# Stick-breaking attention in a two-block kernel: the masks of a head by one product in the streamed type

## What was changed

The mask constant and the identity are copied once, by ScalarE, into tiles of the streamed type, in an early slot of the first block. A head's two mask products become one of 256 columns: its moving operand is the mask tile read twice, and its output is blocks 0 and 2 of the logits. The plain fp32 masks move into space that the first block fills later. TensorE waits once, before the first head, for the copies.

```diff
--- before.py
+++ after.py
@@ -204,11 +204,10 @@
         WL = sb("WL", [P, RING, CHUNK_KT, NT], F32R)
         junk = sb("junk", [P, NT])
         ident = sb("ident", [P, P])
-        tri_le = sb("tri_le", [P, P])
-        tri_gt = sb("tri_gt", [P, P])
         neg_tri = sb("neg_tri", [P, P])
         neg_ones = sb("neg_ones", [P, P])
-        neg_mask = sb("neg_mask", [P, P])
+        ident_r = sb("ident_r", [P, P], F32R)
+        mask_r = sb("mask_r", [P, P], F32R)
         smean = sb("smean", [P, TB])
         sroot = sb("sroot", [P, TB])
         inv = sb("inv", [P, 7, TB])
@@ -225,6 +224,9 @@
         LA = sb("LA", [P, TB, GLA_KW], at=late_b)
         wgu = sb("wgu", [RANK, GLA_KW], at=late_b + 4096)
         bgb = sb("bgb", [P, GLA_KW], at=late_b + 6144)
+        tri_le = sb("tri_le", [P, P], at=late_a + 9216)
+        tri_gt = sb("tri_gt", [P, P], at=late_a + 9728)
+        neg_mask = sb("neg_mask", [P, P], at=late_b + 9216)
         WG = sb("WG", [P, KT, RANK], at=late_b + 8192)
 
         BIAS = sb("BIAS", [P, HEADS, 3 * P], at=o1)
@@ -353,6 +355,7 @@
 
             return lambda n: (x_scaled, first + n + 1)
 
+        masks_r = sem("masks_r")
         m_ready = sem("m_ready")
         weighted, scaled_act, scaled_dve = sem("weighted"), sem("scaled_act"), sem("scaled_dve")
         inv_both, gnw_in = sem("inv_both"), sem("gnw_in")
@@ -916,8 +919,8 @@
                           start=True, stop=False, skip_group_check=True)
                 pe.matmul(z[:, T:3 * P], QKB[half(h), h // 2, 1, P:T], QKB[half(h), h // 2, 0, P:T],
                           start=False, stop=False, skip_group_check=True)
-                pe.matmul(z[:, 0:P], ident[:], neg_mask[:], start=False, stop=False, skip_group_check=True)
-                pe.matmul(z[:, T:3 * P], ident[:], neg_mask[:], start=False, stop=True,
+                pe.matmul(z[:, 0:3 * P].rearrange("p (b q) -> p b q", q=P)[:, 0:3:2, :], ident_r[:],
+                          wide(mask_r[:, None, :], [P, 2, P]), start=False, stop=True,
                           skip_group_check=True).then_inc(z_full, 1)
 
             def arguments(h):
@@ -952,6 +955,7 @@
                     if first == 0:
                         pe.wait_ge(qk_copied, PAIRS // 2 + 7)
                         pe.wait_ge(qk_copied_v, PAIRS // 2 + 7)
+                        pe.wait_ge(masks_r, 1)
                     logits(first)
                 if third is not None:
                     weigh_stick(third)
@@ -1123,7 +1127,11 @@
                     act.activation(M[:, hp, 1, :], tp[:, bank, T:2 * T], ACT.Copy).then_inc(qk_copied, 1)
 
             def gla_slot(s):
-                if s == LOG_SLOT - 1:
+                if s == GATE_SLOT - 3:
+                    act.wait_ge(masks, 6)
+                    act.activation(ident_r[:], ident[:], ACT.Copy)
+                    act.activation(mask_r[:], neg_mask[:], ACT.Copy).then_inc(masks_r, 1)
+                elif s == LOG_SLOT - 1:
                     act.preload_act_table_set("natural_log_exp_and_others")
                 elif s == LOG_SLOT:
                     act.wait_ge(logit_step, 4)
```

## The computation

```python
def stick_breaking_attention(q, k, v):
    B, S = q.shape[0], q.shape[1]                      # 1, 256; 16 heads of 64
    nb = S // BLOCK                                    # two blocks of 128 queries
    ...
    def one_block(args):
        qblk, i = args
        z = jnp.einsum('bqhd,bkhd->bhqk', qblk, k).astype(jnp.float32) * scale
        tpos = i * BLOCK + jnp.arange(BLOCK)
        causal = kpos[None, :] < tpos[:, None]
        log_beta = jax.nn.log_sigmoid(z)
        log_fail = jnp.where(causal, jax.nn.log_sigmoid(-z), 0.0)
        suffix = lax.cumsum(log_fail, axis=3, reverse=True) - log_fail
        a = jnp.where(causal, jnp.exp(log_beta + suffix), 0.0)
        return jnp.einsum('bhqk,bkhd->bqhd', a.astype(v.dtype), v)
```

## Baseline

| what | us |
| --- | --- |
| median of 3 runs (lowest, highest) | 2686.63 (2686.5, 2686.89) |
| profiled execution: its own time | 2687.53 |
| its span in the profile | 2685.8 |
| TensorE busy (PE), share of the span | 2654.6, 99% |
| TensorE weight loads (PEld) | 2184.4, 81% |
| VectorE busy (DVE) | 1456.6, 54% |
| ScalarE busy (ACT) | 1322.2, 49% |
| stretch 1535 to 1680 us, PE / DVE / ACT busy | 145.00 / 72.06 / 75.28 |

### One profiled run, no edit

The page is one execution under the profiler, slowest core; times in us unless marked ns, Lnnn a source line. Parts: engine busy times, 40 slices in busy tenths (PEclk is TensorE's granted clock), DMA queues, the critical chain, the costliest instruction groups (busy, mean ns, idle before and its releaser), DMA issues.

```text
span 2685.8 us, 35119 instructions
## 1 busy us (share of the span) xinstructions
PE 2654.6 (99%) x12225; PEld 2184.4 (81%) x12225; DVE 1456.6 (54%) x1717; ACT 1322.2 (49%) x1680; POOL 17.7 (1%) x39
## 2 busy tenths in 40 slices
PE   8999999999999999999999999999999999999998
PEld 7778788888888888888787888878888888888886
DVE  4545555666666654455655554456555454544453
ACT  5444445666556643345544455534464545453443
POOL 1000000000000000000000000000000000000000
PEclk9999999999999999999999999999999999999999
DMA  7544556666565666665554544655666666666664
GB/s 254 170 142 141 148 176 184 185 183 188 178 192 174 194 198 192 194 196 189 167 167 137 156 126 126 179 180 182 187 187 189 188 192 188 188 188 206 193 195 142
DMA packets 255193, 479.49 MB, mean 179 GB/s; under 512 B 15206, under 2 KB 31704, under 8 KB 254836
## 3 DMA queue, kind: packets, MB, share of 16 engines
q1 hardware_dynamic: 253700, 471.97, 57.8%
q0 software_dynamic: 1392, 6.12, 0.6%
HBM read 475.93 MB, written 2.10 MB: 178 GB/s over the span
## 4 chain that ended last, share of the span: by engine, by line
PE 97%; ACT 1%; DVE 1%; DMA 0%; issue 0%; SPq 0%; ACTq 0%; DVEq 0%
PE acc L541 30%; PE acc L543 30%; PE acc L542 30%; PE tp L566 1%; PE tp L631 1%; PE tp L823 1%; PE tp L614 1%; PE tp L613 0%; PE tp L622 0%; PE tp L915 0%; ACT WH L1039 0%; PE tp L938 0%; PE tp L654 0%; PE tp L1001 0%; DVE WL L1415 0%; DMA X<-in_x_dram 0%
## 5 line engine op out<-in xcount | busy, mean ns | idle before, releaser
L1415 DVE TENSOR_TENSOR WL<-WR,WH 128x1024 fp32r<-128x1024 f32 x892 | 1090.1, 1225 | 1049.4 <-ACT WH L1039 1048.9
L1039 ACT ACTIVATE WH<-WR 128x1024 fp32r<-128x1024 f32 x892 | 943.0, 1059 | 1254.5 <-PE acc L543 1243.1
L541 PE MATMUL acc<-WH,AH 128*128 128x512 f32 x2048 | 810.1, 396 | 2.4 <-ACT PG L1333 2.4
L543 PE MATMUL acc<-WH,AL 128*128 128x512 f32 x2048 | 799.6, 390 | 0.0
L542 PE MATMUL acc<-WL,AH 128*128 128x512 f32 x2048 | 798.6, 390 | 0.0
L541 PEld LDWEIGHTS acc<-WH,AH 128*128 128x128 f32 x2048 | 385.3, 188 | 87.5 <-issue 8.2
L543 PEld LDWEIGHTS acc<-WH,AL 128*128 128x128 f32 x2048 | 385.2, 188 | 82.1
L542 PEld LDWEIGHTS acc<-WL,AH 128*128 128x128 f32 x2048 | 385.7, 188 | 77.3 <-issue 0.2
L541 PE MATMUL acc<-WH,BH 128*128 128x512 f32 x704 | 274.6, 390 | 0.0
L543 PE MATMUL acc<-WH,BL 128*128 128x512 f32 x704 | 274.0, 389 | 0.0
L542 PE MATMUL acc<-WL,BH 128*128 128x512 f32 x704 | 273.9, 389 | 0.0
(11 more groups left out here) (265 smaller groups left out, 1670.4 us busy)
## 6 DMA issues: line engine op xcount, KB each, us to landing
WR<-in_w_in_dram SPq DMA_DIRECT2D x200, 512.0 KB, 3.7
WR<-in_w_ffn_up_dram SPq DMA_DIRECT2D x176, 512.0 KB, 3.7
WR<-in_w_ffn_down_dram SPq DMA_DIRECT2D x176, 512.0 KB, 4.3
WR<-in_w_ffn_in_dram SPq DMA_DIRECT2D x176, 512.0 KB, 3.8
WR<-in_w_out_dram SPq DMA_DIRECT2D x64, 512.0 KB, 3.7
WR<-in_w_in_dram SPq DMA_DIRECT2D x64, 256.0 KB, 3.0
WR<-in_w_ple_gate_dram SPq DMA_DIRECT2D x32, 512.0 KB, 3.9
WR<-in_w_branch_a_dram SPq DMA_DIRECT2D x16, 512.0 KB, 3.7
```

The source lines that it names most:

```text
L541: pe.matmul(o, H[:, kt + k, cols], WH[:, s, k], start=begin, stop=False)
L543: mm = pe.matmul(o, L[:, kt + k, cols], WH[:, s, k], start=False, stop=end)
L1039: act.activation(WH[:, n % RING], WR[:, n % RING], ACT.Copy).then_inc(hi_done, 1)
L1415: dve.tensor_tensor(WL[:, n % RING], WR[:, n % RING], WH[:, n % RING].bitcast(F32), ALU.subtract).then_inc(lo_done, 1)
```

## Timing with the edit

Run time stayed within half a per cent, down by 0.21%.

The changed kernel takes 2680.78 us (median of 14 runs, 2679.28 to 2682.81); the kernel before takes 2686.61 us (14 runs, 2685.49 to 2687.28). That is 5.83 us less, a ratio of 0.9979 with a 95% interval of 0.9971 to 0.9987.

The account below looks back on a forecast made before the run. TensorE was taken to bound the stick-breaking stage; cutting a head's masks from 0.55 to 0.21-0.22 us saves 0.33, sixteen heads 5.3 us, giving 2681.3 us, 8 times in 10 between 2680.0 and 2683.2.

Parts of the forecast that it names:

- TensorE sets the end there, so what it saves comes off the end.: Stick-breaking stage beside streamed projection tiles: TensorE always has a next instruction, 97% of the last-ending chain is its own.
- The new product costs what the gate's products of its shape cost, 0.11 to 0.12 us, and a stall of 0.1.: A head's merged 128x256 streamed mask product: 0.21 to 0.22 us with one stall, saving 0.33 a head.
- The old masks hold two stalls, 0.1 for the step from half-height to full-height products and 0.09 for the step from plain fp32 to the streamed type; behind the new product they overlap.: A head's masks, 0.55 us before: stalls of about 0.1 and 0.09; if they add up, saving 3.8 us.
- ScalarE's two copies fit into idle time.: ScalarE near 46 us: copying both constants once fits where it idles 1.64 us before a conversion.
- The rest of the program stays as long as it was: Outside the stick-breaking stage: no change is named; the whole 5.3 us saving comes from the sixteen heads' masks.
- the bound of 0.2%: Whole kernel: below 2681.3 us is faster by over 0.2%, chance 0.48; within 0.2% 0.49; slower 0.03.

## Afterwards

### Why the prediction held, and which step of it failed

The main cause is the type. With the products merged into one but left in plain fp32 the kernel took 2687.09 us, no gain; with two products left as two but in the streamed type it took 2682.72 us; with both, 2680.78 against 2686.61 us. The stage of the attention shrank from 139.1 to 134.1 us, and TensorE was busy through all of it (145.00 of the 145 us from 1535 to 1680 us in both).

- *TensorE sets the end there, so what it saves comes off the end.* Right: the sixteen heads save 0.32 us each by the timeline (0.78 to 0.46 us from the mask to the second streamed matmul), 5.1 us, and the stage is 5.0 us shorter. No engine gave any of it back.
- *The new product costs what the gate's products of its shape cost, 0.11 to 0.12 us, and a stall of 0.1.* Right: it takes 0.11 us and waits 0.11 us; with the product left out the stage is shorter by 0.125 us a head. Forecast were 0.33 us a head and 5.3 us in all, measured 0.32 and 5.0.
- *The old masks hold two stalls, 0.1 for the step from half-height to full-height products and 0.09 for the step from plain fp32 to the streamed type; behind the new product they overlap.* This step failed. There is one stall, that of the height. The 0.09 us were read from a streamed matmul that is recorded as starting early: the second mask starts only 0.14 us before it (1556.75 and 1556.89), although a plain fp32 product of 128 columns takes 0.22 us at full height, so the longer row of the streamed matmul (0.32 instead of 0.23 us to the next) holds the rest of the mask. Counted over all these rows, two products of 0.22 us and one stall of 0.11 make the 0.55 us that the old masks cost. With the streamed mask put right behind a plain fp32 product, ahead of the logits, the stage stayed at 134.1 us, and the mask cost 0.12 us there. That the sum came out nearly right is luck: an overlap of two stalls and a single one are the same 0.1 us. The page "FP8 and Floating Point Precision" of the Trainium skill, section "TensorE Precision Notes", says that true fp32 makes four passes through the array; the trace agrees, with 256 columns in 0.43 us in plain fp32 (two records of 0.215) and in 0.11 in the streamed type.
- *ScalarE's two copies fit into idle time.* Right: 0.3 us each, and 1.26 us were left idle behind them.
- *The rest of the program stays as long as it was* (the forecast put it at nothing, without a word on it). This did not hold. Outside the stage the profiled pair gained another 2.9 us. Of these 1.2 lie ahead of it, at the program's start. The other 1.7 us lie behind it: TensorE waits 2.36 us there in both kernels, and only in the kernel before the clock then fell to 1.2 GHz. Over six profiled executions the rest behind the stage was 1007.4 to 1007.5 us with that fall and 1005.8 without. The median of the kernel without any mask fits this: its stage is 2.0 us shorter than that of the kernel with the mask ahead of the logits, and its time 2680.33 against 2680.58 us.

The time, 2680.78 us, lies 0.5 us under the forecast of 2681.3. The stage gives 5.0 of the 5.83 us between the medians. That the remaining 0.8 us come from the clock falling less often is argued: only the profiled executions, one of each kernel, show where it fell. The mean granted clock of each run, kept to three decimals, points the same way. Of the changed kernel's 14 runs two have 0.997 of full speed, and they are its slowest (2682.65 and 2682.81 us); the twelve others have 0.998 (2679.28 to 2682.13). With the mask ahead of the logits the two runs at 0.997 are again the slowest (2682.57 and 2682.76 us against 2679.85 to 2681.08). Of the kernel before, 26 of 33 runs have 0.997, and of the kernel without a mask ten of eleven. Why it falls at one position of the wait and not at another stays open; no run moved the wait alone. The page "TensorE: Matmul & The Clock Gate" of the Trainium skill, section "What's actually happening", says that the watch on TensorE's activity runs freely and is not reset when a kernel starts; that the fall came and went between kernels with the same wait agrees with it, and no run here shows the mechanism.

The forecast lay on the bound of 0.2%, and the measured ratio, 0.9979 with 0.9971 to 0.9987, does not say on which side of it the change falls.

### What to carry to other kernels

Small constant products that stand among streamed ones are worth a look for their type before their number: here the merge alone gave nothing, and the type alone 0.22 of 0.32 us a head. Read what a product costs from its start to the second start behind it, and subtract the pure length of each record before calling the rest a stall; the recorded start of a matmul may lie inside the one ahead of it. When a change of a few microseconds moves the work behind it, look at the granted clock behind each wait before crediting the change with the whole difference.

### What the runs showed of the hardware

- The step from products of 64 rows (half height) to one of 128 rows (full height) costs about 0.2 us on TensorE: a gap of 0.09 us ahead of the first full-height matmul (the second of two half-height records, 0.27 us long, starts at 1554.37 in the changed kernel and takes 0.11, half of the 0.22 between two products of 128 columns; the mask is recorded at 1554.57) and 0.11 us by which that matmul is longer (0.39 instead of 0.28). It comes with a plain, a streamed and no mask.
- The step back to 64 rows costs about as much. In the kernel without a mask the last full-height product and the first logits product start 0.32 us apart (1553.96 to 1554.28), against 0.22 where the height stays, and that logits product of 256 columns takes 0.54 us to the next (1554.28 to 1554.82), against 0.43 at full height. A head makes both steps, about 0.4 us; over sixteen heads that is an estimate of 6.4 us, more than the change gained, and it is still in the stage.
- At a step the weights are not loaded ahead. TensorE's weight loads in the changed kernel:

```profile
1554.57 0.19 PEld L922 LDWEIGHTS tp<-mask_r,ident_r 128*128 128x128 f32 x1
1554.68 0.19 PEld L544 LDWEIGHTS acc<-WH,XH 128*128 128x128 f32 x1
1554.80 0.19 PEld L545 LDWEIGHTS acc<-WL,XH 128*128 128x128 f32 x1
```

The mask's load starts with its matmul (both at 1554.57); the next two loads start 0.11 and 0.23 us ahead of theirs (1554.79 and 1555.03). That the load left uncovered is part of the step's cost is argued, not shown.

- A wait of 2.36 us was followed by a fall of the clock to 1.2 GHz in four of six profiled executions, at a cost of 1.6 to 1.7 us.
- Shorter waits can be followed by a fall too. In all six profiled executions TensorE waits 1.38 to 1.41 us and, 5 us later, 1.99 to 2.03 us near 1322 and 1327 us, and the granted clock over 1320 to 1335 us is 0.89; in the kernel before it is 0.50 from 1330 to 1332. This fall is in every kernel, so it makes no difference between them.
